# Layer-norm means among the recurrence levels, and one low half behind each gated sum

## The chip, the cores and the metric

One core of a Trainium2 chip. The time is that of one execution on the device in microseconds (us), the median of several runs. TensorE (PE) multiplies, VectorE (DVE), ScalarE (ACT) and GpSimd (POOL) do the elementwise work, and SyncE's queue (SP) starts the DMAs.

## The reference

One layer of a decoder, for a prompt of 1024 tokens and 8 samples of 4 tokens (T = 1056 columns), all in float32, D = 1024, d_ff = 2816:

```
mod = silu(c) @ w_ada + b_ada
sh1, sc1, g1, sh2, sc2, g2 = (m[:, None, :] for m in jnp.split(mod, 6, axis=-1))
h = rmsnorm(x, norm_mix_w) * (1.0 + sc1) + sh1
z = h @ w_in + b_in
q_raw, f_raw, i_raw, og_raw, glu_a, glu_b, gate_a, gate_b = jnp.split(z, IN_SPLITS, axis=-1)
o_a, s_new = hgrn2_branch(q_raw, f_raw, i_raw, og_raw, lb, hgrn_norm_w, s0)
o_b, buf_new = conformer_conv_branch(glu_a, glu_b, buf, conv_dw_w, conv_dw_b, conv_ln_w, conv_ln_b)
merged = jnp.concatenate([jax.nn.sigmoid(gate_a) * o_a, jax.nn.sigmoid(gate_b) * o_b], axis=-1) @ w_out
x = x + g1 * merged
h2 = rmsnorm(x, norm_ffn_w) * (1.0 + sc2) + sh2
gg, uu = jnp.split(h2 @ w_ffn_in, 2, axis=-1)
x = x + g2 * ((jax.nn.silu(gg) * uu) @ w_ffn_out)
```

The first branch is a gated recurrence per head (8 heads of 128). The second is a depthwise convolution of 31 taps over the tokens, followed by a layer norm over the 1024 channels (mean, centring, variance, scale, silu).

## The kernel before, in words

**Products in three parts.** Every float32 operand is split in a high half (rounded to the fast format fp32r) and a low half (the rest), and a product is hi*hi + hi*lo + lo*hi. For a block of weights of 1024 x 128, SP loads `w_raw`, ACT copies it to `w_hi` (`hi`, line 2253) and DVE subtracts it to `w_lo` (`low`, line 1557), each in two buffers. ACT may write `w_hi` only when the block two before has been multiplied.

**Order of the stages.** (1) Start: x is turned and normed. (2) Per head, seven input tiles; meanwhile the recurrence of the head before and the convolution. (3) Eight last input tiles (gate_b, one per group of 128 channels): 72 matmuls a tile, in four stretches of 18 between the slots. (4) 24 output tiles: three groups of 352 columns (g = 0, 1, 2) by 8 row blocks j. Each takes two blocks of weights (kk = 0 with the first branch, kk = 1 with the second) and 48 matmuls. (5) The feed-forward part. TensorE's order is written out by hand.

**The last input tiles.** Small pieces of work on TensorE, the fills, stand in slots among the matmuls: after rows 1, 3, 5 and twice after row 7 of a tile (`LAST_AFTER`). The list `LAST` sets their order for TensorE and for DVE. The fills of head 7 are `N_VT0`, `N_VT1`, `N_MISC`, `N_DG`, then the seven levels of the decay matrix (`N_LV` and on, called levels 0 to 6 here), `N_SATT`, `N_KT0`, `N_KT1` (turning k), `N_KTS` (k of the samples), `N_KV0`, and so on. Three fills `mu` (means 0 to 2) give the channel mean of the convolution for 512, 512 and 32 tokens, out of `ysum`. The fill `lnss` gives the sum of squares.

Fills write in turn to two small banks R, so fill n waits until fill n - 2 has been read (`small`, `evac`). KTS is two behind KT0. `N_KT0` and `N_KT1` are read by ACT (line 2335), the levels and the means by DVE. After a level's fill DVE brings q and k up by a level (`level_up`, lines 1585 and 1586), and the next level's fill waits for that k.

In DVE's code, once mean 2 has been read (`if m == 2`), each recurrence fill is followed by one `centre(j)` (line 1814: `yb` minus the mean, channel group j) and, two steps behind it, one `add_square` (line 1822). ACT squares each centred group (`ln_square`, line 2392) by a fixed list per tile. In tile 3 it is:

```
if j == 3:
    spread(h7, rec7(N_LV + LVB - 1))
    for n in range(6, NJ):
        ln_square(n)
    fill_read(N_KT0, h7, rec7(N_KT0))
    fill_read(N_KT1, h7, rec7(N_KT1))
```

At every fifth fill of the list (`LOW_AT`) DVE makes a `w_lo`: at fill 5 that of tile 2, at fill 10 that of tile 3, at fill 15 that of tile 4. ACT makes the `w_hi` of tile 3 at the head of its step j = 2, that of tile 4 at the head of j = 3.

**The output tiles.** Their moving operand is the merged input: 16 row groups c per column group, high halves `m_hi` by ACT (`merged_hi`, line 2414), low halves `m_lo` by DVE (`merged_low`, line 1843). Rows 8 to 15 of each 16 are first multiplied with the convolution's result: for g = 0 by DVE (`gated_first`, line 1858), else by POOL (line 2770). In tile n DVE makes the `w_lo` of tile n + 1's first block, adds squares of x (`x2_add`, line 1955), makes the merged low halves of `M_AT[n]`, makes the `w_lo` of the second block, and then the gated sum x + g1 * Z (line 1925), which ACT's square waits for (line 2470). ACT's order in a tile has all the high halves of `M_AT[n]` ahead of the second `w_hi`. In tiles g > 0 a fill for the sum of squares of x (`x2_fill`, n = 0 at line 1234, n = 1 at line 1128) stands inside the second block, behind row 5 of its 8.

Of the kernel before, what the change touches and what calls it, by code (L numbers as in the profile page):

```python
# [29 lines left out]
NJ = D // P  # L30
# [51 lines left out]


REC7 = NFILL * (NJ - 1)
LAST = ([("rec", n) for n in range(N_LV)] + [("mu", n) for n in range(3)] + [("rec", n) for n in range(N_LV, N_KV0)]
        + [("lnss", 0), ("rec", N_KV0), ("rec", N_KV1), ("lnr", 0), ("rec", N_O0), ("rec", N_O1), ("lnr", 1),
           ("rec", N_OS), ("lnr", 2)] + [("rec", n) for n in range(N_KVS0, NFILL)])
LAST_PAUSE = 29
# [49 lines left out]
M2 = 2 * NJ  # L138
# [106 lines left out]
def program(nc, x_prompt, x_sample, state_hgrn, state_conv, c_prompt, c_sample, w_ada, b_ada, norm_mix_w, w_in, b_in,  # L245
# [219 lines left out]
    def zfree(tile):  # L465

        return z_free[tile.par], tile.half + 1
# [142 lines left out]
    with ctx:  # L610
# [343 lines left out]
        def _(pe):  # L954
# [331 lines left out]
            def x2_fill(g, n):  # L1286

                bank = small(Idx(R_X2 + 2 * g + n))
                if n == 0:
                    pe.wait_ge(x2_summed, NJ * (g + 1))  # L1290
                    last = token_sums(bank, ysum[:, group(g)], GW)
                else:
                    pe.wait_ge(x2_recip, g + 1)
                    last = rows_of(bank, 0, GW, rs9)
                last.then_inc(fill_done, 1)

            for n in range(G * NJ):
                g, j = divmod(n, NJ)
                pe.wait_ge(*zfree(Idx(Z_OUT + n - 2)))
                for kk in range(2):  # L1300
                    fill = X2_BESIDE.get(g, {}).get(j) if kk == 1 else None
                    products(Idx(Z_OUT + 2 * n + kk), [Z[n % 2][:, 0, 0:GW]], NJ,
                             lambda kt, _: m_hi[kk][:, kt, group(g)], lambda kt, _: m_lo[kk][:, kt, group(g)],
                             kk == 0, kk == 1, lambda: x2_fill(g - 1, fill), () if fill is None else (5,),
                             (lambda kt: pe.wait_ge(m_split, M2 * g + NJ * kk + kt + 1)) if j == 0 else None)


# [150 lines left out]
        def _(dve):  # L1458
# [96 lines left out]
            def low(b, n=8):  # L1555
                dve.wait_ge(w_hi_ready, b.v + 1)
                st.tell(V.tensor_tensor(w_lo[b.par][:, 0:n, :], w_raw[b.par][:, 0:n, :],  # L1557
                                        w_hi[b.par][:, 0:n, :].bitcast(F32), ALU.subtract), w_split, b.v + 1)
# [281 lines left out]
            def merged_low(c):  # L1840
                raw, m_h, m_l = merged_at(c)
                dve.wait_ge(m_hi_ready, c + 1)
                st.tell(V.tensor_tensor(m_l, raw, m_h.bitcast(F32), ALU.subtract), m_split, c + 1)
# [5 lines left out]
            def gated_first(j):  # L1849

                c = NJ + j
                if j < 6:
                    dve.wait_ge(*m_landed(c))
                    own = merged_at(c)[0]
                else:
                    dve.wait_ge(*zfree(Idx(ZT + j)))
                    own = tab[j % 2][:, 0:GW]
                st.tell(V.tensor_tensor(merged_at(c)[0], own, yb[:, j, group(0)], ALU.mult), m_prod, j + 1)
# [42 lines left out]
            st.settle()  # L1901
            st.do(V.memset(ysum[:, :], 0.0))
            st.settle()
            for j in range(4):
                gated_first(j)
            dve.wait_ge(h_group_read, 1)
            for c in range(NJ):
                merged_low(c)
            for j in range(4, 7):
                gated_first(j)  # L1910
            for c in range(NJ, NJ + 4):
                merged_low(c)
            low(Idx(Z_OUT + 1))
            gated_first(NJ - 1)
            for c in range(NJ + 4, M2):
                merged_low(c)
            dve.wait_ge(block_done, Z_OUT)

            def gated_add(out, base, psum, sec, j, t0, t1):
# [39 lines left out]
            for n in range(G * NJ):  # L1959
                g, j = divmod(n, NJ)  # L1960
                low(Idx(Z_OUT + 2 * n + 2))
                if n:
                    st.settle()
                    x2_add(n - 1)
                for c in M_AT.get(n, ()):
                    merged_low(c)
                for m in LN_AT.get(n, ()):
                    silu(m)
                low(Idx(Z_OUT + 2 * n + 3))
                if j in X2_BESIDE.get(g, {}):  # L1970
                    x2_evac(g - 1, X2_BESIDE[g][j])
                t = Idx(Z_OUT + n)
                dve.wait_ge(block_done, Z_OUT + 2 * n + 2)
                dve.wait_ge(xr_loaded[n // (NJ // 2)], 16)
                a, b = g * GW, (g + 1) * GW
                todo = gated_add(x2[:, j, a:b], x2[:, j, a:b], Z[n % 2][:, 0, 0:GW], G1, j, a, b)
                for m, make in enumerate(todo):
                    st.settle()
                    ins = make()
                    st.do(ins) if m < len(todo) - 1 else st.tell(ins, *zfree(t))  # L1980
            st.restart()


# [261 lines left out]
        def _(act):  # L2245
# [141 lines left out]
            def ln_square(j):  # L2387
                act.wait_ge(centred, j + 1)
                wait(act, ln_added, j - 2)
                if j == 1:  # L2390
                    act.wait_ge(*evac(rec7(N_LV)))
                A((v, f)[j % 2][:, :] if j else ysum[:, :], yb[:, j, :], ACT.Square).then_inc(ln_squared, 1)
# [23 lines left out]
            for j in range(NJ):  # L2416
                hi(Idx(ZT + j + 1))
                if j == 0:
                    tile_read(SGA, Idx(NJ - 1), Idx(ZT - 1), None)
                else:  # L2420
                    gate_b(j - 1)
                if j == 0:
                    fill_read(N_VT0, h7, rec7(N_VT0))
                    fill_read(N_VT1, h7, rec7(N_VT1))
                if j == 1:
                    for n in range(2):
                        ln_square(n)
                if j == 2:
                    for n in range(2, 6):
                        ln_square(n)  # L2430
                if j == 3:
                    spread(h7, rec7(N_LV + LVB - 1))
# [4 lines that stand above are left out]
                if j == 4:  # L2437
                    fill_read(N_O0, h7, rec7(N_O0))
                    fill_read(N_O1, h7, rec7(N_O1))
                    for n in range(0, 4):  # L2440
                        ln_apply(n)
                if j == 5:
                    fill_read(N_OS, h7, rec7(N_OS))
                    for n in range(4, 8):
                        ln_apply(n)
                    scale(h7)
                    for n in range(8, 12):
                        ln_apply(n)
                if j == 7:
                    for c in range(M2 - 1):  # L2450
                        merged_hi(c)


            hi(Idx(Z_OUT + 1))
            gate_b(NJ - 1)
            merged_hi(M2 - 1)

# [420 lines left out]
```

## Time and profile before

| | |
|---|---|
| median of 3 runs | 1910.36 us (1909.33 to 1912.45) |
| the profiled execution's own time | 1907.86 us |
| its span, first to last instruction | 1906.1 us |
| TensorE's mean granted clock | 0.996 of full |
| TensorE busy | 98% of the span |
| VectorE busy | 74% |
| ScalarE busy | 35% |
| GpSimd busy | 12% |

The profile is of one execution. Around its span lie 1.8 us in which no instruction runs (1907.86 less 1906.1). TensorE's matmuls are pipelined and overlap, so a busy TensorE says only that it did not stand. Rows of the timeline give the start, the time taken, and in brackets how long the engine stood before and what ended that. Starts within one engine's rows can therefore be subtracted to get the price of a step.

### The profile page before, as it was taken

How to read it: one execution, taken by the hardware profiler on the slowest of the kernel's cores; microseconds unless marked ns; L12 is line 12 of the kernel's file. 1: busy time of each engine (PE TensorE's matmuls, PEld its weight loads, DVE VectorE, ACT ScalarE, POOL GpSimd, SP SyncE). 2: the span in 40 equal slices, each digit the busy share in tenths (PEclk: the TensorE clock that was granted, in tenths of full speed). 3: DMA queues.
4: the chain of work that ended last, by engine and by line, in shares of the span. 5: the costliest groups of instructions: out<-in, count | busy, mean ns of one | idle time of the engine just before them, and what ended most of it. 6: DMA issues, size and time to landing. Idle time of an engine off the chain costs nothing.

```text
span 1906.1 us, 38795 instructions
## 1 busy us (share of the span) xinstructions
PE 1874.0 (98%) x15832; PEld 1820.0 (95%) x15832; DVE 1412.5 (74%) x2068; ACT 674.3 (35%) x1175; POOL 231.5 (12%) x301
## 2 busy tenths in 40 slices
PE   7999999999999999999999999999999999999998
PEld 6999999999999999998999999999999999999998
DVE  6797979787878888797676666566469988985653
ACT  4322313141322313232454433333445444443432
POOL 5500000000000000000002357476000000000000
PEclk8999999999999999999999999999999999999999
DMA  9722132323130413223277644554542333327653
GB/s 285 225 64 68 46 106 57 105 58 106 50 101 25 125 37 82 80 75 96 74 247 227 193 131 138 165 164 142 153 128 85 94 100 108 94 71 217 194 166 109
DMA packets 382010, 228.22 MB, mean 120 GB/s; under 512 B 17479, under 2 KB 375015, under 8 KB 381824
## 3 DMA queue, kind: packets, MB, share of 16 engines
q1 hardware_dynamic: 381424, 225.11, 40.3%
q8 instruction: 122, 2.00, 0.4%
q10 hardware_dynamic: 416, 0.72, 0.1%
q14 instruction: 48, 0.39, 0.1%
HBM read 195.69 MB, written 30.96 MB: 119 GB/s over the span
## 4 chain that ended last, share of the span: by engine, by line
PE 90%; DVE 5%; DMA 2%; ACT 1%; SPq 1%; issue 1%; POOL 0%; ACTq 0%; DVEq 0%; POOLq 0%
PE Z L1092 36%; PE Z L1074 28%; PE Z L1379 5%; PE Z L1380 5%; PE Z L1381 5%; PE R L1113 2%; DVE w_lo L1557 1%; PE Z L1037 1%; PE R L1169 1%; DMA w_raw<-in_w_out_dram 1%; PE R L1119 1%; ACT w_hi L2253 1%; PE R L1195 1%; PE R L1202 1%; PE R L1176 1%; PE R L1204 1%
## 5 line engine op out<-in xcount | busy, mean ns | idle before, releaser
L1092 PE MATMUL Z<-h_hi,w_hi 128*128 128x352 f32 x1488 | 499.2, 336 | 2.3 <-issue 2.3
L1092 PE MATMUL Z<-h_hi,w_lo 128*128 128x352 f32 x1488 | 478.1, 321 | 0.0
L1092 PE MATMUL Z<-h_lo,w_hi 128*128 128x352 f32 x1488 | 477.6, 321 | 0.0
L2253 ACT ACTIVATE w_hi<-w_raw 128x1024 fp32r<-128x1024 f32 (+1 forms) x227 | 235.0, 1035 | 673.4 <-PE Z L1092 360.8
L1557 DVE TENSOR_TENSOR w_lo<-w_raw,w_hi 128x1024 fp32r<-128x1024 f32 (+1 forms) x225 | 285.0, 1267 | 228.7 <-ACT w_hi L2253 220.0
L1706 DVE SCALAR_TENSOR_TENSOR yb<-up,vec,yb 128x1024 f32 (+1 forms) x240 | 308.3, 1285 | 28.9 <-DVE yb L1706 4.6
L1092 PEld LDWEIGHTS Z<-h_hi,w_hi 128*128 128x128 f32 x1488 | 279.5, 188 | 16.2 <-issue 14.1
L1092 PEld LDWEIGHTS Z<-h_lo,w_hi 128*128 128x128 f32 x1488 | 280.3, 188 | 0.5 <-issue 0.5
L1092 PEld LDWEIGHTS Z<-h_hi,w_lo 128*128 128x128 f32 x1488 | 279.2, 188 | 0.0
L1074 PE MATMUL Z<-act_hi,w_hi 128*128 128x352 f32 x528 | 171.8, 325 | 0.1
L1379 PE MATMUL Z<-h_hi,q_hi 128*128 128x352 f32 x528 | 171.0, 324 | 0.0
L1380 PE MATMUL Z<-h_lo,q_hi 128*128 128x352 f32 x528 | 169.5, 321 | 0.0
L1074 PE MATMUL Z<-act_hi,w_lo 128*128 128x352 f32 x528 | 169.2, 320 | 0.0
L1074 PE MATMUL Z<-act_lo,w_hi 128*128 128x352 f32 x528 | 169.2, 320 | 0.0
L1074 PE MATMUL Z<-h_hi,w_hi 128*128 128x352 f32 x352 | 113.7, 323 | 0.0
L1381 PE MATMUL Z<-h_hi,lo_s 128*128 128x352 f32 x352 | 112.9, 321 | 0.0
L1074 PE MATMUL Z<-h_hi,w_lo 128*128 128x352 f32 x352 | 112.9, 321 | 0.0
L1074 PE MATMUL Z<-h_lo,w_hi 128*128 128x352 f32 x352 | 112.8, 320 | 0.0
L2773 POOL TENSOR_TENSOR rs<-ms,mhalf 128x8 f32<-128x8 f32 x1 | 1.7, 1669 | 831.7 <-DVE ms L1889 831.7
L1074 PEld LDWEIGHTS Z<-act_hi,w_hi 128*128 128x128 f32 x528 | 99.0, 188 | 0.7 <-issue 0.6
L1380 PEld LDWEIGHTS Z<-h_lo,q_hi 128*128 128x128 f32 x528 | 99.3, 188 | 0.0
L1074 PEld LDWEIGHTS Z<-act_lo,w_hi 128*128 128x128 f32 x528 | 99.3, 188 | 0.0
(365 smaller groups left out, 3422.0 us busy)
## 6 DMA issues: line engine op xcount, KB each, us to landing
w_raw<-in_w_in_dram SPq DMA_DIRECT2D x64, 512.0 KB, 5.9
w_raw<-in_w_out_dram SPq DMA_DIRECT2D x48, 512.0 KB, 4.3
w_raw<-in_w_ffn_out_dram SPq DMA_DIRECT2D x47, 512.0 KB, 4.3
w_raw<-in_w_ffn_in_dram SPq DMA_DIRECT2D x44, 512.0 KB, 3.8
raw_a<-in_w_ffn_in_dram SPq DMA_DIRECT2D x88, 256.0 KB, 2.9
aw<-in_w_ada_dram SPq DMA_DIRECT2D x32, 512.0 KB, 5.2
w_raw<-in_w_ffn_out_dram SPq DMA_DIRECT2D x24, 384.0 KB, 3.5
ada_w<-in_w_ada_dram SPq DMA_DIRECT2D x16, 512.0 KB, 7.1
```

The lines of the kernel that those rows point to most:

```text
L1037: last = mm(Z[b][:, g, 0:GW], w[:, kt, :], x[:, kt, g * GW:(g + 1) * GW], start=kt == 0 and m == 0, stop=kt == NJ - 1 and m == 2)
L1074: last = mm(out, w[:, kt, :], x(kt, g), start=first and kt == 0 and m == 0, stop=last_block and kt == n - 1 and m == 2)
L1092: last = mm(out, w[:, kt, :], x[:, kt, cols], start=kt == 0 and m == 0, stop=kt == NJ - 1 and m == 2)
L1113: return transpose(out, in_, ident[0:m, 0:m])
L1119: last = mm(bank[32 * c:32 * c + 32, ADA_COL:ADA_COL + P], ct[:, kt + c % 2, :], aw[c // 2][:, kt + c % 2, :], start=kt == 0, stop=kt == N ...
L1169: last = mm(bank[p:p + BAND, c * w:(c + 1) * w], k[:, t:t + BAND], halves(qd[:, t:t + BAND], 1 << lv, 1), start=True, stop=True)
L1379: mm(out, w_h, x_hi, start=fresh and kt == 0, stop=False, skip_group_check=not fresh)
L1380: mm(out, w_h, x_lo, start=False, stop=False, skip_group_check=not fresh)
L1381: last = mm(out, w_l, x_hi, start=False, stop=kt == KH - 1, skip_group_check=not fresh)
L1557: st.tell(V.tensor_tensor(w_lo[b.par][:, 0:n, :], w_raw[b.par][:, 0:n, :], w_hi[b.par][:, 0:n, :].bitcast(F32), ALU.subtract), w_split, b. ...
L1706: ins = V.scalar_tensor_tensor(yp, xp, w, yp, ALU.mult, ALU.add)
L2253: A(w_hi[b.par][:, 0:n, :], w_raw[b.par][:, 0:n, :], ACT.Copy).then_inc(w_hi_ready, 1)
```

## The change

Four edits of order; no operation is added or taken away.

1. In `LAST` the means alternate with levels: mean 0, level 0, mean 1, level 1, mean 2, level 2, where it was mean 0, 1, 2, level 0, 1, 2. ACT's list gets one square in step j = 1 and five in j = 2, where it had two and four.
2. At the start of the output stage DVE makes two gated products, not four, before the first eight low halves. On ACT the `w_hi` of the second output block stands behind 12 merged high halves instead of 15, and DVE's last four low halves stand otherwise around the last gated product.
3. The fill for the sum of squares of x stands behind row 7 of the second block instead of row 5.
4. In an output tile the last of DVE's merged low halves stands behind the gated sum.

```diff
--- before.py
+++ after.py
@@ -82,7 +82,8 @@
 
 
 REC7 = NFILL * (NJ - 1)
-LAST = ([("rec", n) for n in range(N_LV)] + [("mu", n) for n in range(3)] + [("rec", n) for n in range(N_LV, N_KV0)]
+LAST = ([("rec", n) for n in range(N_LV)] + [(kind, n + first) for n in range(3) for kind, first in (
+            ("mu", 0), ("rec", N_LV))] + [("rec", n) for n in range(N_LV + 3, N_KV0)]
         + [("lnss", 0), ("rec", N_KV0), ("rec", N_KV1), ("lnr", 0), ("rec", N_O0), ("rec", N_O1), ("lnr", 1),
            ("rec", N_OS), ("lnr", 2)] + [("rec", n) for n in range(N_KVS0, NFILL)])
 LAST_PAUSE = 29
@@ -1301,7 +1302,7 @@
                     fill = X2_BESIDE.get(g, {}).get(j) if kk == 1 else None
                     products(Idx(Z_OUT + 2 * n + kk), [Z[n % 2][:, 0, 0:GW]], NJ,
                              lambda kt, _: m_hi[kk][:, kt, group(g)], lambda kt, _: m_lo[kk][:, kt, group(g)],
-                             kk == 0, kk == 1, lambda: x2_fill(g - 1, fill), () if fill is None else (5,),
+                             kk == 0, kk == 1, lambda: x2_fill(g - 1, fill), () if fill is None else (7,),
                              (lambda kt: pe.wait_ge(m_split, M2 * g + NJ * kk + kt + 1)) if j == 0 else None)
 
 
@@ -1901,19 +1902,20 @@
             st.settle()
             st.do(V.memset(ysum[:, :], 0.0))
             st.settle()
-            for j in range(4):
+            for j in range(2):
                 gated_first(j)
             dve.wait_ge(h_group_read, 1)
             for c in range(NJ):
                 merged_low(c)
-            for j in range(4, 7):
+            for j in range(2, 7):
                 gated_first(j)
             for c in range(NJ, NJ + 4):
                 merged_low(c)
             low(Idx(Z_OUT + 1))
+            for c in range(NJ + 4, M2 - 1):
+                merged_low(c)
             gated_first(NJ - 1)
-            for c in range(NJ + 4, M2):
-                merged_low(c)
+            merged_low(M2 - 1)
             dve.wait_ge(block_done, Z_OUT)
 
             def gated_add(out, base, psum, sec, j, t0, t1):
@@ -1962,7 +1964,8 @@
                 if n:
                     st.settle()
                     x2_add(n - 1)
-                for c in M_AT.get(n, ()):
+                merged_now = M_AT.get(n, ())
+                for c in merged_now[:-1]:
                     merged_low(c)
                 for m in LN_AT.get(n, ()):
                     silu(m)
@@ -1978,6 +1981,8 @@
                     st.settle()
                     ins = make()
                     st.do(ins) if m < len(todo) - 1 else st.tell(ins, *zfree(t))
+                for c in merged_now[-1:]:
+                    merged_low(c)
             st.restart()
 
 
@@ -2423,10 +2428,9 @@
                     fill_read(N_VT0, h7, rec7(N_VT0))
                     fill_read(N_VT1, h7, rec7(N_VT1))
                 if j == 1:
-                    for n in range(2):
-                        ln_square(n)
+                    ln_square(0)
                 if j == 2:
-                    for n in range(2, 6):
+                    for n in range(1, 6):
                         ln_square(n)
                 if j == 3:
                     spread(h7, rec7(N_LV + LVB - 1))
@@ -2447,11 +2451,13 @@
                     for n in range(8, 12):
                         ln_apply(n)
                 if j == 7:
-                    for c in range(M2 - 1):
+                    for c in range(NJ + 4):
                         merged_hi(c)
 
 
             hi(Idx(Z_OUT + 1))
+            for c in range(NJ + 4, M2 - 1):
+                merged_hi(c)
             gate_b(NJ - 1)
             merged_hi(M2 - 1)
 
```

DVE in the last input tiles, tiles 1 and 2. `murow` rows are the reads of means (3 in all; the first stands ahead of these rows), `qd`, `k` and `attc` are a level's work, `yb<-yb,murow` is `centre`, `w_lo` is `low`. Before:

```order
L1557 TENSOR_TENSOR w_lo_68<-w_raw_64,w_hi_66 128x1024
L1882 TENSOR_SCALAR murow<-R 128x512
L1882 TENSOR_SCALAR murow<-R 128x32
L1585 TENSOR_TENSOR qd<-qd,f 128x528
L1586 TENSOR_TENSOR k<-k,f 128x528
L1590 COPY q1s<-qd 128x32
L1591 COPY k1s<-k 128x32
L1637 COPY_PREDICATED attc<-masks,R 128x128
L1814 TENSOR_TENSOR yb<-yb,murow 128x1056
```

Now (lines lie one further down), from the read of mean 1 on:

```order
L1883 TENSOR_SCALAR murow<-R 128x512
L1586 TENSOR_TENSOR qd<-qd,tot 128x264x2
L1587 TENSOR_TENSOR k<-k,tot 128x264x2
L1638 COPY_PREDICATED attc<-masks,R 128x64x2
L1883 TENSOR_SCALAR murow<-R 128x32
L1586 TENSOR_TENSOR qd<-qd,tot 128x128x4
L1587 TENSOR_TENSOR k<-k,tot 128x128x4
L1638 COPY_PREDICATED attc<-masks,R 128x32x4
L1815 TENSOR_TENSOR yb<-yb,murow 128x1056
L1558 TENSOR_TENSOR w_lo_69<-w_raw_65,w_hi_67 128x1024
```

The first centring stood behind level 0's work, with w_lo of tile 3 (w_lo_69) two levels later. Now it stands behind level 2's work, with that w_lo directly behind it.

ACT in the same tiles: `w_hi` is `hi`, `ta` and `tb` from Z are the gates, `yb` inputs with no `vec` are the squares. Before:

```order
L2392 ACTIVATE ysum<-yb 128x1056
L2392 ACTIVATE f<-yb 128x1056
L2253 ACTIVATE w_hi_67<-w_raw_65 128x1024
L2384 ACTIVATE tb<-Z,vec 128x1056
L2392 ACTIVATE v<-yb 128x1056
L2392 ACTIVATE f<-yb 128x1056
L2392 ACTIVATE v<-yb 128x1056
L2392 ACTIVATE f<-yb 128x1056
L2253 ACTIVATE w_hi_66<-w_raw_64 128x1024
```

Now:

```order
L2397 ACTIVATE ysum<-yb 128x1056
L2258 ACTIVATE w_hi_67<-w_raw_65 128x1024
L2389 ACTIVATE tb<-Z,vec 128x1056
L2397 ACTIVATE f<-yb 128x1056
L2397 ACTIVATE v<-yb 128x1056
L2397 ACTIVATE f<-yb 128x1056
L2397 ACTIVATE v<-yb 128x1056
L2397 ACTIVATE f<-yb 128x1056
L2258 ACTIVATE w_hi_66<-w_raw_64 128x1024
```

The w_hi of tile 3 (w_hi_67) stood behind two squares and now stands behind one. The w_hi of tile 4 (the second w_hi_66) stands behind six squares in both, so its place is the same and the centrings that those squares wait for are what has moved.

DVE in one output tile of group 0 (tile 2): `w_lo_68` and `w_lo_69` are the two blocks' w_lo, `x<-Z` is the gated sum, `m_lo` the merged low halves. Before, from the addition of squares on:

```order
L1955 TENSOR_TENSOR ysum<-ysum,tb 128x352
L1843 TENSOR_TENSOR m_lo_a<-mbuf_129,m_hi_a 128x352
L1843 TENSOR_TENSOR m_lo_a<-mbuf_130,m_hi_a 128x352
L1843 TENSOR_TENSOR m_lo_a<-mbuf_131,m_hi_a 128x352
L1557 TENSOR_TENSOR w_lo_69<-w_raw_65,w_hi_67 128x1024
L1925 SCALAR_TENSOR_TENSOR x_58<-Z,mod,x_58 128x352
```

Now:

```order
L1957 TENSOR_TENSOR ysum<-ysum,tb 128x352
L1844 TENSOR_TENSOR m_lo_a<-mbuf_129,m_hi_a 128x352
L1844 TENSOR_TENSOR m_lo_a<-mbuf_130,m_hi_a 128x352
L1558 TENSOR_TENSOR w_lo_69<-w_raw_65,w_hi_67 128x1024
L1927 SCALAR_TENSOR_TENSOR x_58<-Z,mod,x_58 128x352
L1844 TENSOR_TENSOR m_lo_a<-mbuf_131,m_hi_a 128x352
```

The third low half went from ahead of w_lo_69 to behind the gated sum. The two tiles' worth of rows are otherwise alike.

## Rows read from the trace of the kernel before

**Rows 1.** The page, busy us (share of the span) of each engine, first line.

```profile
PE 1874.0 (98%) x15832; PEld 1820.0 (95%) x15832; DVE 1412.5 (74%) x2068; ACT 674.3 (35%) x1175; POOL 231.5 (12%) x301
```

**Rows 2.** Windows: busy us of each engine, clock, DMA; last input tiles, contended output tiles.

```profile
core 0: us, PE busy (x) PEld busy (x) DVE busy (x) ACT busy (x) POOL busy (x), PEclk, DMA share, GB/s
855.00:980.00 125.00, 120.49 (x1237) 113.36 (x1236) 93.24 (x164) 50.37 (x94) 2.17 (x2) 1.00 0.39 119
1085.00:1125.00 40.00, 38.73 (x240) 37.63 (x239) 29.10 (x31) 13.92 (x19) 35.80 (x35) 1.00 0.44 129
```

**Rows 3.** Waits of TensorE from 857 to 1300: line, releaser, total us, times, longest.

```profile
PE R L1169 <- DVE k L1586: 2.3, 2, 1.5
PE Z L1074 <- DVE w_lo L1557: 2.2, 5, 0.6
PE R L1176 <- DVE k L1586: 0.9, 2, 0.4
PE R L1234 <- DVE ysum L1955: 0.8, 1, 0.8
PE R L1272 <- DVE ysum L1746: 0.7, 1, 0.7
```

**Rows 4.** Timeline of TensorE (start, us, engine, line, operation): level 2, KTS.

```profile
883.15 0.73 PE L1169 MATMUL R<-qd,k 128*32 128x16 f32 x64 [1.53 <-DVE k L1586]
...
912.26 0.27 PE L1113 MATMUL R<-ident,k 128*32 128x128 f32 x1
```

**Rows 5.** Timeline of DVE in the last input tiles: centrings, levels, w_lo, an addition.

```profile
880.22 1.26 DVE L1814 TENSOR_TENSOR yb<-yb,murow 128x1056 f32<-128x1056 f32 x1
...
883.52 1.26 DVE L1814 TENSOR_TENSOR yb<-yb,murow 128x1056 f32<-128x1056 f32 x1
884.70 0.69 DVE L1585 TENSOR_TENSOR qd<-qd,tot 128x512 f32<-128x512 f32 x1
...
886.35 1.26 DVE L1814 TENSOR_TENSOR yb<-yb,murow 128x1056 f32<-128x1056 f32 x1
...
888.89 1.22 DVE L1557 TENSOR_TENSOR w_lo<-w_raw,w_hi 128x1024 fp32r<-128x1024 f32 x1
...
908.85 1.26 DVE L1814 TENSOR_TENSOR yb<-yb,murow 128x1056 f32<-128x1056 f32 x1
...
911.39 1.22 DVE L1557 TENSOR_TENSOR w_lo<-w_raw,w_hi 128x1024 fp32r<-128x1024 f32 x1
912.71 1.26 DVE L1822 TENSOR_TENSOR ysum<-ysum,f 128x1056 f32<-128x1056 f32 x1
```

**Rows 6.** Timeline of ACT there: w_hi of tile 3, square 7, reads of KT0 and KT1.

```profile
885.81 1.04 ACT L2253 ACTIVATE w_hi<-w_raw 128x1024 fp32r<-128x1024 f32 x1
...
910.14 1.09 ACT L2392 ACTIVATE f<-yb 128x1056 f32<-128x1056 f32 x1 [2.32 <-DVE yb L1814]
911.14 1.06 ACT L2335 ACTIVATE ktok<-R 128x512 f32<-128x512 f32 x2
```

**Rows 7.** Timeline of TensorE near the start of the program.

```profile
20.18 1.35 PE L983 MATMUL Z<-ident,xrow 128*128 128x128 f32 x8 [3.08 <-DMA xrow<-in_x_prompt_dram]
```

**Rows 8.** Windows near the start, columns as in rows 2.

```profile
20.60:23.90 3.30, 2.76 (x16) 2.46 (x14) 1.83 (x4) 2.04 (x5) 2.83 (x4) 0.54 1.08 264
30.90:37.60 6.70, 6.08 (x46) 5.21 (x47) 4.47 (x8) 2.23 (x5) 2.83 (x5) 0.52 1.12 291
```

**Rows 9.** Timelines of ACT, DVE and TensorE in the output tiles of group 0.

```profile
977.37 1.05 ACT L2253 ACTIVATE w_hi<-w_raw 128x1024 fp32r<-128x1024 f32 x1
...
978.59 1.21 DVE L1557 TENSOR_TENSOR w_lo<-w_raw,w_hi 128x1024 fp32r<-128x1024 f32 x1
...
979.86 0.43 PE L1074 MATMUL Z<-m_hi_b,w_hi 128*128 128x352 f32 x1 [0.61 <-DVE w_lo L1557]
...
1011.08 0.43 PE L1074 MATMUL Z<-m_hi_b,w_hi 128*128 128x352 f32 x1 [0.45 <-DVE w_lo L1557]
```

**Rows 10.** Timeline of DVE in the contended output tiles.

```profile
1094.35 1.98 DVE L1843 TENSOR_TENSOR m_lo_b<-mbuf,m_hi_b 128x352 fp32r<-128x352 f32 x2
1096.25 1.97 DVE L1557 TENSOR_TENSOR w_lo<-w_raw,w_hi 128x1024 fp32r<-128x1024 f32 x1
```

## The prediction

> **What bounds the kernel now.** I read the busy shares first, then TensorE's own waits, then the engines that end those waits. TensorE is busy 1874.0 of 1906.1 us [rows 1], and the stages around the change are no different: 120.49 of 125 us in the last input tiles, 38.73 of 40 in a stretch of output tiles [rows 2]. So nothing but the idle time of TensorE is there to be won, 4.5 us in the last input tiles. The list of its waits there shows what ended them [rows 3]: DVE's sum of channels (0.7, before mean 0), DVE's k of the levels (2.3 in two waits of the 16-column fills, 0.9 in two of the wider ones: levels 5 and 6), and, in the output tiles, DVE's w_lo (2.2 in five waits) and DVE's sum of squares (0.8, one wait). The 2.3 are 1.53 before level 2, which stands back to back with level 1 at a tile's end [rows 4], and 0.76 before level 4.
>
> The fills up to the eighth head's KTS (transposes of k of the sample tokens) need DVE (their operands) and ACT (it empties the banks). The reader should see in the DVE rows that DVE hardly rests between its first centring (880.22) and its last (908.85) [rows 5], and in the ACT rows that the read of KT0 and KT1 stands directly behind the last square [rows 6]. KTS started at 912.26 [rows 4], when that read, begun at 911.14, was just half done. Nothing was spare there.
>
> **Edit 1, the order of the fills.** The same fills run, each at its old price. Levels 0 and 1 go ahead of means 1 and 2, and level 2 follows mean 2.
> - Gain: level 2 no longer waits for DVE's work on level 1, which ends one slot sooner. Its 1.53 us goes [rows 4].
> - Loss: DVE centres only once mean 2 is read. The means' last part now comes just ahead of level 2 instead of ahead of level 0, so the first centring follows level 2's work instead of level 0's. I walk this chain:
>  1. Level 2's products, 883.15 to 883.88 before [rows 4], lose the wait of 1.53 and end at 882.35. DVE begins about 0.15 later, works 1.65 on level 2 (884.70 to 886.35 [rows 5]) and centres first at 884.15, against 880.22.
>  2. Between first and last centring the old rows have 908.85 - 880.22 = 28.63 us [rows 5]. Levels 1 and 2 lie in there now and will not: 2.04 (881.48, the end of the first centring, to 883.52) and 1.65 [rows 5]. That leaves 24.94.
>  3. A second split of weights moves in, ahead of the last two centrings: 1.32 (911.39 to 912.71 [rows 5]).
>  4. On ACT one square (before two) stands ahead of the w_hi of tile 3, six ahead of that of tile 4, and the centrings they wait for come later now. DVE's w_lo of tile 3 must wait for centring 0, its square (1.00, 910.14 to 911.14) and w_hi (1.04) [rows 6]: 2.1 us with DVE idle, where the old order found w_hi made (885.81) long before DVE came for it (888.89) [rows 5, 6]. For tile 4 the same 2.1 is covered in part by one addition, 1.26 (the row of 912.71 [rows 5]), so 0.9 idles, rounded up.
>  5. Sum: 24.94 + 1.32 + 2.1 + 0.9 = 29.3. The last centring starts at 884.15 + 29.3 = 913.4 and ends 1.26 later at 914.7; square 7 to 915.7; KT0's bank is read by half of 1.06 us [rows 6], at 916.3.
> - KTS shares its bank with KT0 and cannot start before that: 916.3 instead of 912.26, **4.05 us later**. The waits before levels 2 to 6 do not matter for this, since TensorE would arrive at about 910.0 (912.26 less 1.53, 0.76 and 0.9, plus some 0.9 still waited at level 4). It stands some 6.3 us in one piece. The sum of squares behind it comes one group after KTS and finds the last addition made; everything later moves with TensorE.
>
> **What the long stand does to the clock.** A wait of 3.08 us for rows of x near the start [rows 7] is followed by a granted clock of 0.54 for 3.3 us; later, behind a stretch of work and small waits, it is 0.52 for 6.7 us [rows 8]. These are the half level, 1.2 instead of 2.4 GHz. The 6.3 us are longer than that wait. Half clock costs half its time in work, 1.65 or 3.35 us; bounds 0 and 3.4. I take **1.7**, since the new wait is a plain stand as in the first row.
> The Trainium skill (TensorE: Matmul & The Clock Gate, "HAM oscillation — how this bites in real kernels") says that a gap in TensorE's work that is too long sends it back to the half clock, which is then paid again on the next work; by this rule a change that gathers small waits into one long one is worse than their sum. The trace agrees at the two places above; with the rule the sum is +3.2, without it +1.5.
>
> **Edit 2, first merged low halves sooner.** DVE makes two gated products instead of four before the eight low halves, so it doesn't stand for the product that came by DMA at 971.14 and the halves start about 3 us before 972.05. That alone gives TensorE nothing, its first block ran without a wait. The second block, wanted at 979.25 and begun at 979.86, waited for w_lo, made at 978.59 right behind w_hi (977.37) [rows 9], which ACT had put behind 15 merged high halves. Now 12 stand ahead; w_hi needs its buffer back from the last input tile, one block of 24 matmuls at 0.16 us ahead of 979.25, so at 975.4. W_lo is then there at 975.4 + 1.05 + 1.21 + 0.1 = 977.8, ahead of the block. Gain 0.6.
>
> **Edit 3, the sum of squares after row 7 instead of 5.** Six more matmuls at 0.16 us start ahead of it: 0.96 covers the 0.8 [rows 3]. Gain 0.8. DVE reads it behind a w_lo whose w_hi needs the end of this very tile, so nothing is late.
>
> **Edit 4, one merged low half behind the gated sum.** Five waits for w_lo make 2.2 us [rows 3]: 0.61 of edit 2, 0.45 at 1011.08 [rows 9], and the remaining 1.2 in three near 1100. There w_lo takes 1.97 us and a merged low half 0.99 (1.98 for two) [rows 10]. One of two goes behind, so w_lo starts up to 0.99 sooner, bounded by w_hi, and no wait for w_lo was longer than 0.6 [rows 3]. Gain 1.2. At 1011.08 ACT's own high half, which keeps its place, holds w_hi; 0.45 stays. The buffers' last reload in SP's queue is allowed some 1.3 us later, but SP stands for the next weight block afterwards in any case and the data is wanted several tiles later: nothing.
>
> **Sum.** +4.05 + 1.7 - 0.6 - 0.8 - 1.2 = **+3.15 us**. On the profiled execution, 1907.86, that gives 1911.0; that execution lies 2.5 under the median of the runs, 1910.36, so in their terms 1913.5. What a measurement can tell from no change is about 0.2%, 3.8 us: 1906.5 to 1914.2.
>
> **Rivals.**
> 1. *The clock does not fall* (a different moment of the fall, or it rises before work resumes): +4.05 - 2.6 = +1.45, 1911.8. For it: a moment may not be met every time. Against it: 3.08 us was enough once.
> 2. *The half clock lasts as long as the second time* and decides the sign: +4.05 + 3.35 - 2.6 = +4.8, 1915.2, slower. It is at TensorE's work behind KTS; from a half clock of some 4.7 us on, after work resumes, the total passes 3.8. The 6.7 us row speaks for it; that row had half-idle work before it, which speaks against.
> 3. *The wait is there and the output tiles win nothing*, because moved halves or reloads collide with others: +4.05 + 1.7 = +5.75, 1916.1. DVE is busy only 29.10 of 40 us even in the contended stretch [rows 2], which speaks against it.
> 4. *The change does what its parts suggest*: the read of KT0 is not late (ACT or DVE gets through sooner than I walk it) and the waits simply go: -2.3 - 0.9 + 0.9 - 2.6 = -4.9, 1905.5, faster. For it: DVE now works on levels where it waited for the means. Against it: to save the whole wait the last centring would have to start 6 us sooner than in the walk, and no row is off by so much.
>
> **Chances and numbers.** Forecast 0.40 (of it 0.30 inside 0.2%, 0.10 over it, as its sum is only 0.6 below the bound); rival 1 0.22, inside; rival 2 0.17 and rival 3 0.09, slower; rival 4 0.12, faster. So faster 0.12, same 0.52, slower 0.36. The range from 1908.5 to 1917.0 leaves out rival 4 and the far end of rivals 2 and 3. Forecast: **1913.5**.
>
> **What would show it.** Right: one wait of TensorE of 5.5 to 7 us before KTS, ended by ACT's read of ktok; first centring near 884, last near 913.4; a granted clock near 0.5 just behind it; no wait of TensorE at 979, 1045 and 1098 to 1111 (all shifted). Wrong: KTS at about 910 with no long wait, or a long wait with the clock still whole (rival 1), or waits before w_lo still there in the output tiles (rival 3). If the wait at KTS is under 3 us, the prediction falls.

## The result, and the profile after

The changed kernel takes 1913.93 us, median of 12 runs (1910.82 to 1916.7); the kernel before, run beside it, 1910.07 us (12 runs, 1908.06 to 1912.51). The medians lie 3.86 us apart. The ratio, which is not the quotient of the two medians, is 1.0017 with a 95% interval of 1.001 to 1.0025, that is +3.2 us (+1.9 to +4.8): slower, clear of zero, and under the 0.2% (3.8 us) that the prediction took for what can be told from no change. A second series of 12 runs gave 1.0013 (1.0004 to 1.0021), +2.5 us. The forecast was 3.15 more, 1913.5 us.

The profiled execution took 1916.7 us (span 1914.9), the slowest of its 12, so it has to be read stage by stage and not by its end. First TensorE's waits from 857 to 1310, which answer to [rows 3] (line numbers are one to two higher now, ACT's five or six):

```profile
PE R L1114 <- ACT ktok L2340: 6.5, 1, 6.5
PE Z L1075 <- issue: 1.2, 1, 1.2
PE R L1170 <- DVE k L1587: 0.9, 1, 0.9
PE R L1273 <- DVE ysum L1747: 0.7, 1, 0.7
PE Z L1075 <- DVE w_lo L1558: 0.2, 1, 0.2
```

Below, a stand is one unbroken time in which TensorE does nothing. Four of the old groups have shrunk or gone, and one wait of 6.5 us, ended by ACT's read of `ktok`, has come. Next the timelines of TensorE, DVE and ACT around it (start, us, engine, line, operation, and in brackets the idle time ahead), which answer to [rows 4 to 6]:

```profile
868.04 1.10 PE L1273 MATMUL R<-ysum,ones 128*128 128x512 f32 x2 [0.73 <-DVE ysum L1747]
...
887.02 0.74 PE L1170 MATMUL R<-qd,k 128*32 128x16 f32 x64
...
917.93 0.39 PE L1114 MATMUL R<-ident,k 128*32 128x128 f32 x1 [6.51 <-ACT ktok L2340]
...
984.68 0.32 PE L1075 MATMUL Z<-m_hi_a,w_hi 128*128 128x352 f32 x1
```

```profile
885.77 1.26 DVE L1815 TENSOR_TENSOR yb<-yb,murow 128x1056 f32<-128x1056 f32 x1
889.13 1.23 DVE L1558 TENSOR_TENSOR w_lo<-w_raw,w_hi 128x1024 fp32r<-128x1024 f32 x1 [2.10 <-ACT w_hi L2258]
...
911.10 1.23 DVE L1558 TENSOR_TENSOR w_lo<-w_raw,w_hi 128x1024 fp32r<-128x1024 f32 x1 [0.74 <-ACT w_hi L2258]
...
915.01 1.26 DVE L1815 TENSOR_TENSOR yb<-yb,murow 128x1056 f32<-128x1056 f32 x1
```

```profile
916.31 1.08 ACT L2397 ACTIVATE f<-yb 128x1056 f32<-128x1056 f32 x1 [1.53 <-DVE yb L1815]
917.30 1.06 ACT L2340 ACTIVATE ktok<-R 128x512 f32<-128x512 f32 x2
```

This execution is late already where the two programs are still alike. The first row of TensorE above is mean 0, its last common work, and the last is the first product of the output tiles. In the kernel before these two stood at

```profile
866.42 1.09 PE L1272 MATMUL R<-ysum,ones 128*128 128x512 f32 x2 [0.73 <-DVE ysum L1746]
...
975.24 0.32 PE L1074 MATMUL Z<-m_hi_a,w_hi 128*128 128x352 f32 x1
```

Those 1.62 us come from the start, whose clock was lower in this execution (windows 0 to 40 us of before, then of after):

```profile
0.00:40.00 40.00, 27.03 (x231) 24.13 (x232) 22.25 (x45) 18.61 (x29) 20.51 (x50) 0.87 0.99 284
```

```profile
0.00:40.00 40.00, 28.51 (x222) 25.09 (x223) 21.71 (x42) 18.60 (x29) 20.20 (x49) 0.79 0.97 281
```

Counted from mean 0, KTS stands at 49.89 instead of 45.84, 4.05 us later. From KTS to the first product of the output tiles it takes 66.75 us instead of 62.98, 3.77 more, with no wait in it. That is the clock (windows of the changed kernel, columns as in [rows 2]):

```profile
913.00:917.90 4.90, 0.00 (x0) 0.00 (x0) 4.39 (x4) 3.33 (x6) 0.00 (x0) 0.80 0.26 105
917.90:922.70 4.80, 4.77 (x17) 4.17 (x18) 1.81 (x4) 0.46 (x1) 0.00 (x0) 0.50 0.40 116
922.80:926.10 3.30, 3.30 (x29) 3.27 (x28) 0.22 (x2) 2.01 (x2) 0.00 (x0) 1.00 0.67 201
926.20:929.50 3.30, 3.30 (x15) 3.30 (x14) 1.88 (x5) 0.00 (x0) 2.13 (x2) 0.50 0.41 167
929.60:985.00 55.40, 55.40 (x386) 53.49 (x386) 39.93 (x81) 27.09 (x67) 0.00 (x0) 1.00 0.41 128
```

One stand is followed by two stretches of half clock (1.2 instead of 2.4 GHz) with a whole one between. The windows lie just inside them; from edge to edge they are 4.8 and 3.4 us long under work. Half of these 8.2 us would be 4.1, and 3.77 were lost. In the whole stretch stands the fill for the layer norm's sum of squares, 18 matmuls of one column each:

```profile
923.83 1.99 PE L1235 MATMUL R<-ones,ysum 128*128 128x1 f32 x18
```

The output tiles, from their first product to their last, take 189.09 us (984.68 to 1173.77) against 190.91 (975.24 to 1166.15). The waits at the second block, at the sum of squares and at 1098 to 1111 are gone; one of 1.18 has come, at 1047.69, where DVE and ACT waited for a block of weights on its way (more on it under the repeat of this kernel):

```profile
1045.28 1.06 ACT L2258 ACTIVATE w_hi<-w_raw 128x1024 fp32r<-128x1024 f32 x1 [2.65 <-DMA w_raw<-in_w_out_dram]
```

```profile
1047.69 0.40 PE L1075 MATMUL Z<-m_hi_a,w_hi 128*128 128x352 f32 x1 [1.18 <-issue]
```

The feed-forward part is untouched, and yet it took 741.13 us against 739.95, which the other executions below show to be scatter. The span's difference of 8.8 is thus 1.6 (start) + 4.05 + 3.8 - 1.8 + 1.2 (feed-forward), and only the middle three, 6.0, belong to the change in this execution.

### The profile page after: what moved, and what is told of

It is laid out like the page before. It is cut to its first block, busy times and chain, and to the rows that moved or that the text cites. A ratio compares the mean times of both kernels' runs of the same rounds, so it can differ in the third digit from the quotient of the medians.

```text
span 1914.9 us, 38795 instructions
## 1 busy us (share of the span) xinstructions
PE 1881.7 (98%) x15832; PEld 1827.9 (95%) x15832; DVE 1410.2 (74%) x2068; ACT 674.6 (35%) x1175; POOL 231.7 (12%) x301
## 4 chain that ended last, share of the span: by engine, by line
PE 94%; DVE 2%; DMA 1%; ACT 1%; SPq 1%; issue 1%; POOL 0%; ACTq 0%; DVEq 0%; POOLq 0%
PE Z L1093 37%; PE Z L1075 30%; PE Z L1380 5%; PE Z L1381 5%; PE Z L1382 5%; PE R L1114 2%; PE R L1170 1%; PE Z L1038 1%; PE R L1196 1%; PE R L1120 1%; PE R L1203 1%; PE R L1205 1%; PE R L1177 1%; DVE yb L1815 1%; DVE w_lo L1558 0%
## 5 line engine op out<-in xcount | busy, mean ns | idle before, releaser
L1558 DVE TENSOR_TENSOR w_lo<-w_raw,w_hi 128x1024 fp32r<-128x1024 f32 (+1 forms) x225 | 279.9, 1244 | 236.7 <-ACT w_hi L2258 228.0
```

## The experiments

Each run has a profile, split at the same four marks: mean 0, KTS, the first product of the output tiles, the last. All lengths are us; "half clock" is what lies under TensorE's work, from edge to edge, so it can be 0.1 longer than a window shown. The series ran on three chips, each beside its own runs of the kernel before. A difference given as "by the medians" is that of the two times; "by the ratio" it is the ratio's.

| kernel | mean 0 to KTS | longest stand | half clock | KTS to output | output tiles | rest |
|---|---|---|---|---|---|---|
| before | 45.84 | 1.5 | 0 | 62.98 | 190.91 | 739.95 |
| after | 49.89 | 6.5 | 4.8 + 3.4 | 66.75 | 189.09 | 741.13 |
| after, again | 49.92 | 6.5 | 4.4 | 64.96 | 189.15 | 741.17 |
| means only | 49.90 | 6.4 | 4.5 + 3.4 | 66.57 | 192.02 | 741.71 |
| output edits only | 45.86 | 1.5 | 0 | 62.98 | 188.39 | 741.39 |
| output edits, again | 45.84 | 1.5 | 0 | 63.01 | 188.89 | 740.57 |
| reads first | 46.30 | 2.9 | 3.4 + 3.4 | 66.19 | 187.73 | 741.78 |
| reads first, sum later | 46.36 | 2.9 | 6.2 | 65.75 | 187.71 | 740.87 |
| square 5 behind | 43.31 | 3.6 | 6.8 | 69.91 | 188.15 | 741.66 |
| square 5 behind, sum later | 43.31 | 2.7 | 3.4 | 67.43 | 188.26 | 739.83 |
| sum two later | 43.30 | 1.3 | 0 | 64.53 | 187.69 | 741.76 |
| low behind only | 45.84 | 1.5 | 0 | 63.01 | 189.09 | 741.23 |
| lows sooner only | 45.84 | 1.5 | 0 | 63.01 | 191.99 | 741.69 |

The first column repeats to 0.06 us for like orders of fills. The last tells what scatter is: 2 us in a stage that no edit touches, before and square 5 behind with the sum later being its two lowest.

**Means only.** Edit 1 on the kernel before (`LAST` and the two lists of squares; the output tiles as before):

```diff
-LAST = ([("rec", n) for n in range(N_LV)] + [("mu", n) for n in range(3)] + [("rec", n) for n in range(N_LV, N_KV0)]
+LAST = ([("rec", n) for n in range(N_LV)] + [(kind, n + first) for n in range(3) for kind, first in (
+            ("mu", 0), ("rec", N_LV))] + [("rec", n) for n in range(N_LV + 3, N_KV0)]
```

> Edit 1 alone (order of means and levels, with its lists of squares), on the kernel before. The walk: one stand of TensorE of 6.0 to 6.6 us before KTS, ended by ACT's read of ktok, in place of the waits of 1.5 before level 2; half clock behind it; against the kernel before +4.05 for the later KTS and +1.7 (the forecast's clock) to +3.8 (what the changed kernel's trace suggests): +5.8 to +7.9 us, ratio 1.0030 to 1.0041. The rival that the output tiles win nothing: as the changed kernel, +3.9 us, 1.0020.

Measured: 1917.18 us against 1909.09, ratio 1.0036 (1.0023 to 1.005), from 5 runs: +8.1 us by the medians, +6.9 by the ratio (+4.4 to +9.5). The stand and the half clock are those of the changed kernel:

```profile
PE R L1114 <- ACT ktok L2336: 6.4, 1, 6.4
PE Z L1075 <- DVE w_lo L1558: 3.0, 5, 1.6
PE R L1170 <- DVE k L1587: 0.9, 1, 0.9
PE R L1235 <- DVE ysum L1956: 0.8, 1, 0.8
PE R L1273 <- DVE ysum L1747: 0.7, 1, 0.7
```

The loss is edit 1's alone, and the expected +5.8 to +7.9 lie inside the interval. The rival that the other edits win nothing falls: by it this kernel had to stand at +3.9, just below the interval. The waits for w_lo are longer than in the kernel before (3.0 for 2.2), by one at the second block of output tile 0, which was 0.61 there [rows 9]:

```profile
990.53 0.43 PE L1075 MATMUL Z<-m_hi_b,w_hi 128*128 128x352 f32 x1 [1.56 <-DVE w_lo L1558]
```

With edit 1 alone that block waits 0.95 us longer. Edit 2 takes this wait away, so it is worth more beside edit 1 than by itself.

**Output edits only.** Edits 2, 3 and 4 on the kernel before, the diffs of the change without `LAST` and the squares.

> Edits 2, 3 and 4 alone, the order of the last input tiles as before. The forecast: -2.6 us (0.6 + 0.8 + 1.2), ratio 0.9986; if the new wait of 1.2 us for a block of weights at the seventh to eighth output tile belongs to the edits, -1.4 us, 0.9993. The rival that the output tiles win nothing: 0, 1.0000. The clock stays whole in the last input tiles.

Measured: 1906.43 us against 1909.09, 0.9981 (0.9972 to 0.999). A second series:

> Edits 2, 3 and 4 alone once more, on the same chip as the run with the sum of squares two fills later: -2.6 us against before (0.9986), with the clock whole in the last input tiles.

1906.30 against 1910.23, 0.998 (0.9971 to 0.9989). The forecast -2.6 (0.9986) lies inside both intervals. By the medians the two series are 2.7 and 3.9 us faster, by the ratios 3.6 and 3.8. The clock is whole in the last input tiles, and there is no wait over 0.7 us in the output tiles of either profile.

**Reads first.** The changed kernel with ACT's list of tile 3 turned round:

```diff
-                    for n in range(6, NJ):
-                        ln_square(n)
                     fill_read(N_KT0, h7, rec7(N_KT0))
                     fill_read(N_KT1, h7, rec7(N_KT1))
+                    for n in range(6, NJ):
+                        ln_square(n)
```

> The changed kernel, with ACT's two reads of KT0 and KT1 ahead of its squares 6 and 7. If KTS is held by that read alone, the wait before it goes and TensorE stands at the sum of squares instead, which needs the last addition by DVE: about 4.5 us, the sum of squares some 4 us sooner than in the changed kernel (2.0 us later than before plus half clock 0 to 3.8 less 1.4 to 2.6 won in the output tiles: 0 to +4 us against before, about +2). If KTS is held by something else (its operands, DVE), nothing changes: +3.9 us.

Measured: 1907.95 us against 1909.09, 0.999 (0.9981 to 0.9999), -1.9 us by the ratio. Moving two reads past two squares takes back more than the whole loss, so KTS was held by that read. The expectation missed where the rest goes: 2.85 us still stand before KTS, and none at the sum of squares. ACT's rows say why:

```profile
906.00 1.09 ACT L2397 ACTIVATE f<-yb 128x1056 f32<-128x1056 f32 x1 [2.42 <-DVE yb L1815]
906.99 1.04 ACT L2258 ACTIVATE w_hi<-w_raw 128x1024 fp32r<-128x1024 f32 x1
907.93 1.12 ACT L2389 ACTIVATE ta<-Z,vec 128x1056 f32<-128x1056 f32 x1
908.96 1.67 ACT L2330 ACTIVATE att<-attc 32x256 f32<-32x256 f32 x4
910.65 1.08 ACT L2340 ACTIVATE ktok<-R 128x512 f32<-128x512 f32 x2
```

The read stands behind square 5, which waits 2.42 us for its centring, and the w_hi, the gate and the copies behind that square. And a stand of 2.85 us, which ended at 911.30, is still followed by half clock (3.21 us more from KTS to output):

```profile
912.60:915.90 3.30, 3.30 (x13) 3.30 (x12) 3.09 (x6) 1.33 (x2) 0.00 (x0) 0.50 0.44 131
916.00:919.30 3.30, 3.30 (x29) 3.21 (x29) 0.65 (x3) 2.08 (x2) 0.32 (x1) 1.00 0.82 245
919.40:922.70 3.30, 3.30 (x14) 3.30 (x13) 2.47 (x5) 0.00 (x0) 1.75 (x2) 0.50 0.40 164
```

**Reads first, sum later.** The same, with `("rec", N_KV0)` ahead of `("lnss", 0)` in `LAST`.

> As the run with the reads first, and the sum of squares one fill later, behind KV0, so that about 2.9 us of products stand ahead of it. If the stand is only a matter of where the last addition is wanted, it shrinks from 4.5 to about 1.5 us and the clock stays whole: -1.5 + 1.5 - 0.9 - 1.4 to -2.6, that is -1 to -3.5 us against before. If the clock falls here too, 0 to +2.

Measured: 1908.26 us, 0.9995 (0.9986 to 1.0004). With no stand at the sum of squares to be removed, nothing is gained: the wait before KTS is 2.90 again and the clock falls again, this time once (6.2 us, 2.77 us lost). The edit was aimed at a wait that did not exist.

**Square 5 behind.** Square 5 moved out of the step ahead of tile 4's w_hi:

```diff
                 if j == 2:
-                    for n in range(1, 6):
+                    for n in range(1, 5):
                         ln_square(n)
                 if j == 3:
                     spread(h7, rec7(N_LV + LVB - 1))
-                    for n in range(6, NJ):
-                        ln_square(n)
                     fill_read(N_KT0, h7, rec7(N_KT0))
                     fill_read(N_KT1, h7, rec7(N_KT1))
+                    for n in range(5, NJ):
+                        ln_square(n)
```

> The changed kernel with the reads of KT0 and KT1 ahead of squares 5, 6 and 7, and square 5 taken out of ACT's step of tile 2, so that w_hi of tile 4 no longer stands behind it. If the chain square 5, w_hi, gate, spread, KT0 is what is left of the wait before KTS (2.9 us in the run with the reads first), that wait goes whole, the 0.74 of DVE before w_lo of tile 4 too, and TensorE stands about 3.6 us at the sum of squares instead. A stand is then still there and the clock falls: against before -1.4 to +1.6 us, near the run with the reads first. If the wait before KTS has another cause it stays at 2.9.

Measured: 1910.96 us against 1910.89, 1.0004 (0.9995 to 1.0013). KTS comes 2.5 us sooner than before, without a wait, and the stand is where and as long as foretold:

```profile
916.27 0.24 PE L1235 MATMUL R<-ones,ysum 128*128 128x1 f32 x1 [3.60 <-DVE ysum L1823]
```

Behind it the clock is 0.50 from 917.5 to 924.3, 6.8 us. So 6.9 us more from KTS to output (3.60 stood, 3.33 for the clock) eat the 2.5 and what the output tiles win.

**Square 5 behind, sum later.** That kernel with KV0 ahead of the sum of squares.

> As the run with square 5 behind, and the sum of squares one fill later, behind KV0. No stand over about 0.7 us is left in the last input tiles. Theory (a stand of 3 us or more, wherever it is, costs itself and half clock behind it; without one the saved waits count): the clock stays whole, -2.4 + 0.7 in the last input tiles and -2.6 in the output tiles, -4.3 us against before (ratio 0.9977), the fastest of all. If the clock falls without a stand, or the saved waits come back elsewhere, -1 to -3 us as the output edits alone.

Measured: 1909.3 us, 0.9995 (0.9986 to 1.0003). The expectation of -4.3 failed, by an error about slots: sum and KV0 stand back to back after row 7, so the swap moved the sum by KV0's own 1.05 us only. The stand was 2.71:

```profile
918.20:919.90 1.70, 1.70 (x16) 1.70 (x16) 1.07 (x4) 0.00 (x0) 0.00 (x0) 1.00 0.81 182
920.00:923.30 3.30, 3.30 (x13) 3.27 (x14) 1.35 (x3) 0.00 (x0) 2.63 (x2) 0.50 0.76 266
```

Work had gone on at the whole clock for 1.7 us before the half came: the fall can lie behind the stand's end. That work was the sum of squares itself, the 18 matmuls of one column, as it was for 1.2 us in the kernel before this one. With the reads first it was KTS, its neighbours and ordinary products, for 1.2 us.

**After, again.** The changed kernel once more.

> The changed kernel once more. The stand before KTS is fixed by the chain (6.3 to 6.6 us). Whether the half clock behind it comes always as 6.8 + 3.4 us, or is another length each time, is seen here: if fixed, +3.8 for the clock again; if it varies, anything from 1.7 to 3.8. Time against before +3.9 us. The wait of 1.2 us for a block of weights near the eighth output tile: absent if it was the chance of one execution's DMA traffic, there again if the edits cause it.

Measured: 1912.91 us against 1910.89, 1.0013 (1.0004 to 1.0021). The stand is 6.46, but now one stretch of half clock follows, of which 4.4 us lie under work, and then the clock is whole:

```profile
918.30:922.70 4.40, 4.38 (x15) 3.78 (x16) 1.81 (x4) 0.45 (x1) 0.00 (x0) 0.50 0.36 109
922.80:985.00 62.20, 62.20 (x436) 60.26 (x435) 43.57 (x90) 30.58 (x71) 2.17 (x2) 1.00 0.44 140
```

The clock's cost is 1.98 us here and 3.77 in the first profile, for the same code and the same stand. The wait of 1.18 for a block of weights is 0.22 this time, so most of its length was that execution's. It is not shown to be chance altogether. The same block is waited for in four more profiles with edit 4 (0.45, 0.37, 0.43 and 0.35) and in none of the three without it. And SP's queue, which loads both, now stands for the low half that edit 4 put later (waits of SP's queue from 1000 to 1060 in the first profile; the kernel before has no such line):

```profile
SPq L765 <- DVE m_lo_b L1844: 1.6, 4, 0.8
SPq L765 <- DVE m_lo_a L1844: 0.3, 1, 0.3
```

**Sum two later.** Square 5 behind, and the sum of squares at the first slot of tile 4:

```diff
-        + [("lnss", 0), ("rec", N_KV0), ("rec", N_KV1), ("lnr", 0), ("rec", N_O0), ("rec", N_O1), ("lnr", 1),
+        + [("rec", N_KV0), ("rec", N_KV1), ("lnss", 0), ("lnr", 0), ("rec", N_O0), ("rec", N_O1), ("lnr", 1),
```

> As the run with square 5 behind, and the sum of squares two fills later, behind KV0 and KV1, at the first slot of the next tile (one fill later stood back to back with KV0 at a tile's end and moved the need by 1.05 us only). Now about 5 us stand ahead of it: the wait of 2.7 to 3.6 us at the sum of squares goes, at most some 0.7 us is waited for the means of squares behind it. Theory: without a stand of 2.7 us or more the clock stays whole and the saved waits count, -2.4 + 0.7 - 2.6 = -4.3 us against before (0.9977), and faster than the output edits alone by 1 to 2 us. Rival (the clock falls without a stand, or the last input tiles give the time back elsewhere): as the output edits alone, -2.6, or less.

Measured: 1905.72 us against 1910.23, 0.9976 (0.9967 to 0.9986), -4.5 us. Its waits and windows:

```profile
PE R L1196 <- DVE ktok_s L1653: 1.3, 1, 1.3
PE R L1170 <- DVE k L1587: 0.9, 1, 0.9
PE R L1273 <- DVE ysum L1747: 0.7, 1, 0.7
PE Z L1075 <- issue: 0.4, 1, 0.4
PE Z L1075 <- DVE w_lo L1558: 0.3, 2, 0.2
```

```profile
908.00:925.00 17.00, 15.71 (x111) 15.03 (x110) 12.58 (x23) 6.19 (x7) 2.17 (x2) 1.00 0.47 147
925.00:985.00 60.00, 60.00 (x410) 58.09 (x409) 46.95 (x90) 34.76 (x78) 0.00 (x0) 1.00 0.47 149
```

No stand over 1.3 us, the clock whole. The last input tiles come to 107.83 us (43.30 + 64.53) against 108.82 before: the order of edit 1 wins 1.0 us once nothing stands behind it. The expected -4.3 was hit by its sum only: it had 1.7 here and 2.6 in the output tiles, and the trace has 1.0 and 3.2. The 1.3 us were not foreseen: KV1 waits for KTS to be read, which DVE does only behind its last centring and an addition. Whether it beats the output edits alone (0.998 on the same chip) the times can't tell; the trace shows 1.0 us.

**Low behind only** and **lows sooner only**: edit 4 and edit 2, each alone on the kernel before. First edit 4.

> Edit 4 alone on the kernel before. Forecast for it -1.2 us; in the waits: those before w_lo near 1098 to 1111 gone, the one of 0.6 at 979 and the one of 0.8 before the sum of squares of x still there. Rival (it wins nothing): waits before w_lo of 2.2 us in all as before.

Measured: 1907.88 us, 0.9988 (0.9978 to 0.9997), -2.35 us. TensorE's waits for w_lo are 0.8, two of them, none after 1013; at the sum of squares of x 0.78 is waited as before. Then edit 2.

> Edit 2 alone on the kernel before. Forecast for it -0.6 us: the wait at the second block of output tile 0 (0.6) gone, the other waits for w_lo (1.6 in all) and the one of 0.8 before the sum of squares of x still there. Rival: waits before w_lo of 2.2 us in all as before.

Measured: 1909.69 us, 0.9998 (0.9989 to 1.0008), -0.5 us by the medians. The wait at the second block is gone, but the output tiles of its profile are 1.1 us longer than before, not shorter (191.99 against 190.91), so a gain from edit 2 alone is not shown. The waits near 1100 stand as before:

```profile
1098.61 0.43 PE L1074 MATMUL Z<-m_hi_b,w_hi 128*128 128x352 f32 x1 [0.47 <-DVE w_lo L1557]
...
1107.48 0.43 PE L1074 MATMUL Z<-m_hi_b,w_hi 128*128 128x352 f32 x1 [0.53 <-DVE w_lo L1557]
```

So edit 4 removed the contended waits: they stand in all three profiles without it and in none of the ten with it. Two of the ten wait elsewhere for w_lo, 0.69 at 1086.91 in the changed kernel's repeat and 0.58 at 1076.98 in that of the output edits. Edit 3 was not run alone; the wait of 0.8 is in all four profiles without it and in none of the nine with it.

## Why the prediction was right

**The walk to KTS.** First centring forecast at 884.15, seen at 884.15 (885.77 less the 1.62 of the start); last 913.4, seen 913.39; KTS 916.3, seen 916.31; DVE idle 2.1 and 0.9, seen 2.10 and 0.74. Term 4.05, seen 4.05 (49.89 less 45.84). The wait foreseen was 6.3 and is 6.51, since TensorE arrived at 909.8 and not at 910.0. The runs with the reads moved show that it is this chain, and its forerunner behind square 5, and not an operand of KTS that holds it.

**The clock.** Forecast 1.7 with bounds 0 and 3.4, seen 3.77 in one profile and 1.98 in the other, and 3.59 in the kernel with the means only. This is the term that was mis-sized. The step that failed is the reading of [rows 8] as a choice, 3.3 us for a plain stand or 6.7 for one with half-idle work. A plain stand gave 4.4 us and 4.8 + 3.4 us under work; the second stretch was in no row, and with it the cost passed the upper bound of 3.4. Rival 1 (the clock does not fall) fell in all seven profiles with a stand of 2.7 us or more. Rival 2's length of half clock, some 6.7 us, was met in profiles of other kernels (6.2 to 6.8) and exceeded in the first of this one; with its 3.77 the sum would be +5.2. The timed medians lie under that, as they would if the clock's cost varies from execution to execution between the two values seen, or if the output tiles won more than the forecast 2.6; how often which cost comes was not measured. Nor was it tested whether the one-column matmuls of the sum of squares have a part in the second fall: they ran in the whole stretch ahead of it all three times, and at a like place in the changed kernel's repeat and with the reads first and the sum later, where no second fall came.

The Trainium skill (TensorE: Matmul & The Clock Gate, "HAM oscillation — how this bites in real kernels") has it that too long a gap is paid again as half clock on the work behind it, and counts the loss as half of the time at the lower level. The traces agree in direction, and in the price where only the time under work is counted: 3.77 us for 8.2, 1.98 for 4.4, 3.33 for 6.8, 1.74 for 3.4.

**The output tiles.** Forecast -2.6. The two timed series of these edits alone give ratios of 0.9981 and 0.998, some -3.7 (-2.7 and -3.9 by the medians), with -2.6 inside both intervals; by the traces, the nine profiles with all three edits have 188.3 us there on the mean, the two with none 190.91 and 192.02, so -3.1. The changed kernel's own two profiles are at the low end with -1.8 each, and the one profile of the kernel before may be on the short side, as the 192.0 of two others suggest. Edit 2's 0.6 and edit 3's 0.8 were right as waits. Edit 4, forecast -1.2, was timed at -2.35 (its interval runs from -0.6 to -4.2), and its trace gives -1.8 (189.09 against 190.91): probably too small, since the listed waits were all that was counted, but the runs don't settle by how much. Its later reload was put at nothing, because SP would stand for the next block of weights in any case. That is not borne out: from 985 to 1180 SP's queue stands 1.5 to 4.5 us for low halves in the ten profiles with edit 4 and not at all in the three without, and the short waits for a block of weights near the eighth tile come only with edit 4. What that costs the executions is open. Rival 3 (nothing won there) is refuted; rival 4 (no long wait, -4.9) is not what the change does, and the -4.5 of the sum two later come near it by chance: rival 4 had 2.3 of its gain in the last input tiles, where that kernel won 1.0.

**The sum.** 4.05 + clock - output: with the forecast's terms +3.15; with the measured ones 4.05 + 2.0 to 3.8 - 3.1 to 3.7, +2.3 to +4.8; timed +3.2 by the ratio (+3.86 by the medians) and, again, +2.5 (+2.0). With the 1.8 of the changed kernel's own profiles in place of the 3.1 to 3.7 it would be +4.3 and +6.0, more than was timed; both were slower than the median of their series. The clock's term was 0.3 to 2.1 too small and the gain of the output tiles, by the middle of its measurements, 0.5 to 1.1; the two errors cancelled in part, and the number was hit better than its terms deserve. The range, 1908.5 to 1917.0, held it.

## What to carry to other kernels

Before moving work later on a helper engine, follow the last item it makes to every bank that the main engine wants back, through the other engine's list: here two reads at the end of ACT's list turned a saved 1.5 us into a stand of 6.5. A stand's price is its own length plus what the clock takes behind it, so a version that spreads the same waits (none over 1.5 us here) can win where the one that gathers them loses. Judge a few microseconds by lengths between marks in the traces, and by several profiles, since in these profiles the start scatters by 3.5 us (mean 0 at 865.00 to 868.50) and the untouched last stage by 2.

## What the runs showed of the hardware that was not expected

- After a single stand the granted clock came back and fell a second time, under unbroken work (0.50, 1.00, 0.50 in windows of 4.8, 3.3 and 3.3 us), in three of seven profiles with a stand of 2.7 us or more. The whole stretch held 1.99 us of one-column matmuls; the same stood there without a second fall in the repeat, so whether they matter is open.
- The half clock need not begin in the stand: after the 2.71 us before the sum of squares the clock stayed whole for 1.7 us of work and then fell. Where it begins in the stand, that part costs nothing: in the repeat 2.4 of 6.8 us of half clock lay in the stand, and 1.98 us were lost for the 4.4 under work.
- The same program with the same stand paid 3.77 us and 1.98 us for the clock. In these thirteen profiles stands of up to 1.53 us in this stage left it whole, and those of 2.7 us and more did not.
